# Denominators of the matrix-memory heads in 12 columns, token on the partition, spread by products

**Profiler page.** How to read it: one execution, slowest core, us unless ns; L and a number is a source line. 1 busy time by engine, 2 the same in 40 slices (tenths; PEclk the granted TensorE clock), 3 DMA queues, 4 the chain that set the end, 5 groups by cost and what they waited for, 6 DMA issues and landing times.

```text
span 1491.3 us, 28287 instructions
## 1 busy us (share of the span) xinstructions
PE 1423.1 (95%) x11458; PEld 1299.8 (87%) x11458; DVE 1090.3 (73%) x1392; ACT 326.3 (22%) x650; POOL 357.8 (24%) x304
## 2 busy tenths in 40 slices
PE   6999999999878998899999999999999999999997
PEld 6999999995433797899999999999996669999997
DVE  7977677667876647788768597769577577787764
ACT  3111102004334332321111221110202362211110
POOL 2533112000630021253321243321200002443310
PEclk9999999999987988999999999999999679999998
DMA  8443542655867102544426344445161315444142
GB/s 312 143 168 113 198 149 100 221 198 187 293 218 272 60 4 95 213 170 169 169 93 237 117 175 169 141 138 209 69 226 59 141 37 207 153 159 161 66 157 89
DMA packets 62698, 233.14 MB, mean 156 GB/s; under 512 B 9003, under 2 KB 18544, under 8 KB 45580
## 3 DMA queue, kind: packets, MB, share of 16 engines
q1 hardware_dynamic: 50426, 224.56, 42.1%
q10 hardware_dynamic: 11554, 6.37, 1.5%
q0 software_dynamic: 624, 0.87, 0.2%
HBM read 225.54 MB, written 6.10 MB: 155 GB/s over the span
## 4 chain that ended last, share of the span: by engine, by line
PE 49%; DVE 5%; POOL 2%; ACT 1%; DMA 1%; issue 1%; POOLq 0%; DVEq 0%; SPq 0%
PE psum L191 15%; PE psum L193 15%; PE psum L192 14%; DVE x L393 1%; DVE pair_hi L177 1%; DMA ring<-in_w_gu 1%; DVE ring_r L186 1%; DVE hidden_hi L389 1%; DVE rstd L297 1%; POOL hidden L305 0%; POOL hidden L307 0%; PE psum L351 0%; PE psum L2725 0%; PE psum L2656 0%; DMA ring<-in_w_cd 0%
## 5 line engine op out<-in xcount | busy, mean ns | idle before, releaser
L191 PE MATMUL psum<-x_hi_r,pair_hi 128*128 128x288 f32 x1736 | 516.5, 298 | 5.7 <-DVE up L598 2.7
L193 PE MATMUL psum<-x_hi_r,ring_r 128*128 128x288 f32 x1736 | 515.2, 297 | 0.0
L192 PE MATMUL psum<-x_lo_r,pair_hi 128*128 128x288 f32 x1608 | 474.8, 295 | 0.0
L186 DVE TENSOR_TENSOR ring_r<-ring,pair_hi 128x2048 fp32r<-128x2048 f32 (+1 forms) x127 | 340.6, 2682 | 4.3
L191 PEld LDWEIGHTS psum<-x_hi_r,pair_hi 128*128 128x128 f32 x1736 | 329.0, 190 | 8.4 <-issue 7.9
L193 PEld LDWEIGHTS psum<-x_hi_r,ring_r 128*128 128x128 f32 x1736 | 328.5, 189 | 0.0
L192 PEld LDWEIGHTS psum<-x_lo_r,pair_hi 128*128 128x128 f32 x1608 | 303.4, 189 | 0.3
L191 PE MATMUL psum<-hidden_hi_r,down_hi 128*128 128x288 f32 x704 | 208.4, 296 | 0.0
L192 PE MATMUL psum<-hidden_r,down_hi 128*128 128x288 f32 x704 | 207.7, 295 | 0.0
L193 PE MATMUL psum<-hidden_hi_r,down_r 128*128 128x288 f32 x704 | 207.0, 294 | 0.0
L177 DVE CAST pair_hi<-ring 128x2048 fp32r<-128x2048 f32 (+1 forms) x126 | 161.8, 1284 | 11.9 <-DMA ring<-in_w_gu 10.7
(11 more groups left out here) (544 smaller groups left out, 1889.8 us busy)
## 6 DMA issues: line engine op xcount, KB each, us to landing
ring<-in_w_gu SPq DMA_DIRECT2D x88, 1024.0 KB, 4.9
down<-in_w_down SPq DMA_DIRECT2D x64, 704.0 KB, 4.4
ring<-in_w_ab SPq DMA_DIRECT2D x18, 1024.0 KB, 5.2
ring<-in_w_cd SPq DMA_DIRECT2D x12, 1024.0 KB, 6.1
ring<-in_cache_k SPq DMA_DIRECT2D x32, 256.0 KB, 4.8
index_keys<-in_cache_k SPq DMA_DIRECT2D x32, 256.0 KB, 5.2
index_keys<-in_cache_i ACTq DMA_DIRECT2D x64, 64.0 KB, 2.7
eight_pages_ds<-in_cache_v SPq DMA_DIRECT2D x16, 256.0 KB, 5.3
```

The source lines that it names most:

```text
L186: return eng.tensor_tensor(lo, a, hi.bitcast(F32), ALU.subtract)
L191: pe.matmul(out, w_hi, x_hi, start=start, stop=False)
L192: pe.matmul(out, w_hi, x_lo, start=False, stop=False)
L193: return pe.matmul(out, w_lo, x_hi, start=False, stop=stop)
```

**Old kernel.**

| engine | busy, us | share |
|---|---|---|
| TensorE, products | 1423.1 | 95% |
| TensorE, weight loads | 1299.8 | 87% |
| VectorE | 1090.3 | 73% |
| ScalarE | 326.3 | 22% |
| GpSimd | 357.8 | 24% |

**Task.**

```python
def mlstm_chunk(state, inp):
...
    A = jnp.exp(D - m_j[:, :, None, :]) * jnp.einsum('bjhd,bshd->bjsh', q, k)
    sc = jnp.exp(inter - m_j)
    num = jnp.einsum('bjsh,bshe->bjhe', A, v) + sc[..., None] * jnp.einsum('bjhd,bhed->bjhe', q, C)
    den = jnp.sum(A, axis=2) + sc * jnp.einsum('bjhd,bhd->bjh', q, n)
    h = num / jnp.maximum(jnp.abs(den), jnp.exp(-m_j))[..., None]
...
yd = head_norm(hd, P['mlstm_gn'][o]).reshape(B, T, H_D * DV_D) * jax.nn.sigmoid(og.astype(F32))
```

**Modification.** For each head and token the denominator is made by products in which the scores are the stationary side and a column of ones the moving one, so that the token is on the partition and 12 columns (three token blocks by four heads) hold all denominators. The floor is transposed into 12 columns too, one ScalarE exponential pair covers it, and VectorE works on the 12 columns. The result is spread over the partitions by products with the identity (`share_spread`) and copied by ScalarE to `cacc`; VectorE multiplies each numerator by it.

```diff
--- before.py
+++ after.py
@@ -2195,7 +2195,8 @@
         n0 = spare2[0:NB, 5376:5632]
         n0t = sb("n0t", [P, NB, 2])
         tmp = sb("tmp", [P, 2, NT])
-        hd, hr = tmp[:, 0], tmp[:, 1]
+        floor_t, size_t, share_t = (tmp[:, 0, 12 * j:12 * j + 12] for j in range(3))
+        both_sizes = ((P, slice(0, 8)), (NS, slice(8, 12)))
         qdec, qsc, qn = sb("qdec", [P, 2, NS]), sb("qsc", [P, 2, NS]), sb("qn", [P, 2, NS])
         cacc = sb("cacc", [P, 4, NT])
         qk = sb("qk", [P, 4, NT])
@@ -2212,7 +2213,6 @@
         kw, kws = sb("kw", [P, 3, 256]), sb("kws", [P, 3, 256])
         wt = sb("wt", [P, 3, 4])
         guT = sb("guT", [P, 3, 4])
-        emj = cacc
         carp = sb("carp", [P, 4, NB])
         carb = sb("carb", [NB, 4])
         VB_rows = c.in_pair_hi("VB_cm", [P, 2, NB, P], 3)
@@ -2451,6 +2451,21 @@
             ln(dve.tensor_scalar(wt[:, 0:2], B[7][:, 0:8].rearrange("p (i h) -> p i h", i=2), 0.125, None, ALU.mult))
             ln(dve.tensor_scalar(wt[0:NS, 2], B[7][0:NS, 8:12], 0.125, None, ALU.mult))
 
+            dve.wait_ge(S["emj_sum"], 2)
+            dve.wait_ge(S["emj_out"], 1)
+            for step in range(3):
+                for n, cols in both_sizes:
+                    den, size = B[1][0:n, cols], size_t[0:n, cols]
+                    if step == 0:
+                        last = dve.scalar_tensor_tensor(size, den, -1.0, floor_t[0:n, cols], ALU.mult, ALU.max)
+                    elif step == 1:
+                        last = dve.tensor_tensor(size, den, size, ALU.max)
+                    else:
+                        last = dve.reciprocal(share_t[0:n, cols], size)
+                if step < 2:
+                    ln(last)
+            last.then_inc(S["emj_out"], 1)
+
             def reciprocal_rows(i):
                 dve.wait_ge(S["var_sd"], i + 1)
                 dve.reciprocal(sd_rows[i][0:8], sd_rows[i][0:8]).then_inc(S["var_rows"], 1)
@@ -2485,12 +2500,8 @@
 
             for h in range(4):
                 dve.wait_ge(S["num_sum"], h + 1)
-                dve.wait_ge(S["emj_out"], 4)
-                num, den = B[2 * h][:, 0:NT], B[2 * h + 1][:, 0:NT]
-                ln(dve.scalar_tensor_tensor(hd[:, :], den, -1.0, emj[:, h], ALU.mult, ALU.max))
-                ln(dve.tensor_tensor(hd[:, :], den, hd[:, :], ALU.max))
-                ln(dve.reciprocal(hr[:, :], hd[:, :]))
-                dve.tensor_tensor(hN[:, 4 + h], num, hr[:, :], ALU.mult).then_inc(S["h_done"], 1)
+                dve.wait_ge(S["emj_out"], 3 + h)
+                dve.tensor_tensor(hN[:, 4 + h], B[2 * h][:, 0:NT], cacc[:, h], ALU.mult).then_inc(S["h_done"], 1)
 
             def sample_state(h, bank):
                 dve.wait_ge(S["cn_sum"], h + 1)
@@ -2566,16 +2577,26 @@
                 act.wait_ge(S["var_sum"], i + 1)
                 act.activation(sd_rows[i][0:8], B[bank][0:8, 0:NT], ACT.Sqrt, scale=1.0 / P, bias=c.eps[0:8, 2:3]).then_inc(S["var_sd"], 1)
 
+            act.wait_ge(S["emj_sum"], 1)
+            for n, cols in both_sizes:
+                last = act.activation(floor_t[0:n, cols], B[0][0:n, cols], ACT.Exp, scale=-1.0)
+            last.then_inc(S["emj_out"], 1)
             deviation(0, 6)
-            for h in range(4):
-                act.wait_ge(S["emj_sum"], h + 1)
-                act.activation(emj[:, h], B[h][:, 0:NT], ACT.Exp, scale=-1.0).then_inc(S["emj_out"], 1)
+
+            def shares(*heads):
+                for h in heads:
+                    act.wait_ge(S["emj_sum"], 3 + h)
+                    act.activation(cacc[:, h], B[2 * (h % 2) + 1][:, 0:NT], ACT.Copy).then_inc(S["emj_out"], 1)
+
             for h in range(4):
                 act.activation(ymix[:, 4 + h], OG[:, h], ACT.Sigmoid).then_inc(S["gates_done"], 1)
+            shares(0, 1)
             act.wait_ge(S["kd_out"], 1)
             act.wait_ge(S["rn_sum"], 2)
             for b in range(NB):
                 act.activation(KB[:, :, b], kws[0:NS, 2].rearrange("p (h d) -> p h d", h=4), ACT.Copy, scale=bm[:, b:b + 1]).then_inc(S["kb_done"], 1)
+
+            shares(2, 3)
 
             def high_part(h):
                 act.wait_ge(ymix_made, h + 1)
@@ -2730,11 +2751,22 @@
                 pe.matmul(B[bank][:, 0:NT], head_rows[:, h], sd_rows[h // 4], start=True, stop=True).then_inc(S["var_all"], 1)
 
             pe.wait_ge(S["qsc_done"], 1)
+            pe.wait_ge(S["yc_done"], 4)
+            for i, (t0, n) in enumerate(TOK):
+                mm = pe.matmul(B[0][0:n, 4 * i:4 * i + 4], gem[:, t0:t0 + n], c.ident[0:4, 0:4], start=True, stop=True)
+            mm.then_inc(S["emj_sum"], 1)
             squares(range(4), B[6][0:8, 0:NT])
+            pe.wait_ge(S["a_done"], 4)
             for h in range(4):
-                pe.wait_ge(S["yc_done"], h + 1)
-                pe.matmul(B[h][:, 0:NT], sel[:, h], gem_rows, start=True, stop=True).then_inc(S["emj_sum"], 1)
-            pe.wait_ge(S["a_done"], 4)
+                one = c.ones[:, 0:1]
+                pe.matmul(B[1][:, h:h + 1], scT[:, 4 + h, 0:P], one, start=True, stop=True)
+                pe.matmul(B[1][:, 4 + h:5 + h], scT[:, 4 + h, P:TP], one, start=True, stop=False)
+                pe.matmul(B[1][:, 4 + h:5 + h], scT[:, 4 + h, TP:ST_COLS], one, start=False, stop=True)
+            for h in range(4):
+                if h % 2 == 0:
+                    pe.matmul(B[1][0:NS, 8 + h:10 + h], qn[:, h // 2], c.half_ones[:, 0:P:64], start=True, stop=False)
+                mm = pe.matmul(B[1][0:NS, 8 + h:9 + h], scs[:, 4 + h], c.ones[0:NS, 0:1], start=False, stop=h % 2 == 1)
+            mm.then_inc(S["emj_sum"], 1)
             for i, (t0, n) in enumerate(TOK):
                 for hp in range(2):
                     o = (i % 2) * 256 + hp * P
@@ -2745,31 +2777,41 @@
             spread(1, 7)
             pe.wait_ge(S["qsc_done"], 1)
             pe.wait_ge(S["c_loaded"], 32)
-            pe.wait_ge(S["emj_out"], 4)
+            pe.wait_ge(S["emj_out"], 1)
+
+            def share_spread(h):
+                for i, (t0, n) in enumerate(TOK):
+                    mm = pe.matmul(B[2 * (h % 2) + 1][:, t0:t0 + n], share_t[0:n, 4 * i + h:4 * i + h + 1].to_broadcast([n, P]), c.ident[0:n, 0:n],
+                                   start=True, stop=True, **sg_)
+                mm.then_inc(S["emj_sum"], 1)
+
             for hp in range(2):
                 two = (2 * hp, 2 * hp + 1)
                 if hp:
+                    for h in two:
+                        pe.wait_ge(S["emj_out"], 1 + h)
+                        share_spread(h)
                     pe.wait_ge(S["kd_out"], 1)
                     pe.wait_ge(S["var_used"], 4)
-                sides = []
                 for h in two:
                     v_ = vd[:, :, h * P:h * P + P]
-                    sides += [(h, 2 * h, v_[:, 0], v_[:, 1], v_[0:NS, 2]), (h, 2 * h + 1, c.ones[:, :], c.ones[:, :], c.ones[0:NS, :])]
-                for h, bn, l0, l1, l2 in sides:
-                    pe.matmul(B[bn][:, 0:TP], l0, scT[:, 4 + h, 0:TP], start=True, stop=False, **sg_)
-                    pe.matmul(B[bn][:, P:TP], l1, scT[:, 4 + h, TP:ST_COLS], start=False, stop=True, **sg_)
+                    pe.matmul(B[2 * h][:, 0:TP], v_[:, 0], scT[:, 4 + h, 0:TP], start=True, stop=False, **sg_)
+                    pe.matmul(B[2 * h][:, P:TP], v_[:, 1], scT[:, 4 + h, TP:ST_COLS], start=False, stop=True, **sg_)
                 if hp == 0:
                     for h in (2, 3):
                         pe.wait_ge(S["var_used"], h - 1)
                         spread(h, 6 + h % 2)
-                for h, bn, l0, l1, l2 in sides:
-                    pe.matmul(B[bn][:, TP:NT], l2, scs[:, 4 + h], start=False, stop=False, **sg_)
+                    pe.wait_ge(S["emj_out"], 2)
+                    share_spread(0)
+                    share_spread(1)
+                for h in two:
+                    pe.matmul(B[2 * h][:, TP:NT], vd[0:NS, 2, h * P:h * P + P], scs[:, 4 + h], start=False, stop=False, **sg_)
                 for b in range(NB):
                     o = TP + b * TS
                     for h in two:
-                        pe.matmul(B[2 * h][:, o:o + TS], c0t[half(h % 2), b, hp], qsc[half(h % 2), hp, b * TS:b * TS + TS], start=False, stop=True, **sg_)
-                for h in two:
-                    pe.matmul(B[2 * h + 1][:, TP:NT], c.ones[half(h % 2), :], qn[half(h % 2), hp], start=False, stop=True, **sg_).then_inc(S["num_sum"], 1)
+                        mm = pe.matmul(B[2 * h][:, o:o + TS], c0t[half(h % 2), b, hp], qsc[half(h % 2), hp, b * TS:b * TS + TS], start=False, stop=True, **sg_)
+                        if b == NB - 1:
+                            mm.then_inc(S["num_sum"], 1)
 
             def mean(h, bank):
                 pe.wait_ge(S["h_done"], h - 3)
@@ -2781,12 +2823,14 @@
             pe.wait_ge(S["padded"], 5)
             pe.wait_ge(S["h_done"], 2)
             mean(4, 0)
+            pe.wait_ge(S["emj_out"], 5)
             mean(5, 1)
```

(1 more changed line is left out.)

**Estimate beforehand.** TensorE and VectorE handing work to each other was taken as the bound, not dense TensorE. Second half at about 1214 us plus 5.3 gives 1219.4 against 1213.01, a loss of about 6 us: 1494.3 us, range 1488.5 to 1499.

**Effect.** Run time went up by 0.72%.

The changed kernel takes 1496.9 us (median of 20 runs, 1490.22 to 1502.26) against 1487.84 us for the kernel before (20 runs, 1479.89 to 1492.83). The ratio is 1.0072, with a 95% interval of 1.0055 to 1.0089, so it is slower by 8 to 13 us. Single runs of one kernel lie up to 13 us apart, more than the effect, so one profile against one other is not enough here.

What follows compares the result with a forecast made beforehand.

Steps and rivals of the forecast that it cites:

- Columns and narrow operations stand ahead of the retention heads' reciprocal: Before the retention heads' scale: columns about 4.5 us, transposes 0.7, six narrow VectorE operations 1.2; reciprocal starts about 5.8 us later.
- The ring of waits through ScalarE: Before heads 2 and 3: ScalarE copies shares and keys (3.28 us) before rounding; second half starts about 1214, not 1204.12 us.
- What was removed wins little: Three VectorE operations per head (reciprocals 7.8 us for four) and half the wide products go; little of it ends last.
- The second half in 5.3 us: Second half of the matrix-memory products on TensorE: about 5.3 us instead of 8.9, as the denominators are gone.
- The strongest way to the other side: Columns under 3 us, key copies in idle time, second half near 1205 us: wins 3.5 us, 1484.8 us; chance of faster 0.13.

**Why the prediction was right in direction and short in size.**

**The main cause.** The change makes the kernel slower by a ratio of 1.0072 (1.0055 to 1.0089), about 10 us, in two parts. At equal granted clock it costs 4.4 us: TensorE, which sets the time here, gets 6.2 us of column products and two groups of share spreads (1.9 and 3.5 us in the profile), and waits 3.1 us for VectorE at the second pair of matrix-memory heads; what was taken from it is 8.5 us of products. With nine of twelve prompt columns, the prompt share spreads and that wait all taken out, the kernel was 5.8 us faster at equal clock and lay 1.4 us below the kernel before. The other 5.6 us are clock: the mean granted clock is 0.9604 instead of 0.9650, and over 184 runs of ten kernels 0.001 of it is worth 1.22 us. Part of this is the added work itself, which ran at 0.50: all column products took 6.2 us there and 3.5 us in an execution that had them at full clock. It is not the whole: with those three parts taken out the mean clock was still 0.9613, and the kernel took 3.1 us longer than the one before (ratio 1.0022, 1.0000 to 1.0045), though it cost less at equal clock. Computing the prompt part of the removed wide denominator products again, with nobody reading it, raised the mean clock of the changed kernel to 0.9637 (by 0.0033, error 0.0010), and the kernel with more work took 1495.5 us against 1496.6, not longer within the error of 1.4.

**Columns and narrow operations stand ahead of the retention heads' reciprocal: right, with terms that missed.** The reciprocal was forecast to start 5.8 us later, and it starts 5.2 us later, counted from the product that spreads the query scale. Near agreement is partly luck. The three terms of the forecast (columns 4.5, transposes 0.7, narrow VectorE operations 1.2) add up to 6.4 and not 5.8 us, and its own price of up to 0.23 us makes 5.5 us of the 24 large column instructions alone. The columns took 6.2 us instead of 4.5, all at half clock; VectorE's narrow operations put the reciprocal back by only 0.1 us more, since it had started 0.7 us behind the squares in the kernel before too; and two groups that both kernels run ahead of the columns ran partly at full clock in that trace, the squares of the retention rows (2.96 us instead of 3.94) and the carries (0.99 instead of 1.79). The 24 prompt instructions took 0.22 us each at a granted clock of 0.50; in the run with only ScalarE's order altered, at full clock, 0.115 us. The Trainium skill ("TensorE: Matmul & The Clock Gate", section "LDWEIGHTS (loading the stationary operand)") says that a weight load costs by its columns, whatever the contraction dimension, and gives columns / 1.2 ns; for 128 columns that is an estimate of 107 ns. The full-clock trace is near it with 0.115 us for an instruction. At half clock it is about twice that, and there the measurement decides. What is moved afterwards added almost nothing: with every prompt column product moving 128 columns instead of one, the 24 instructions took 2.88 us against 2.77, both at full clock.

**The ring of waits through ScalarE: right as a mechanism, overvalued as a cost.** The forecast was that share copies and key copies on ScalarE would stand ahead of its rounding of the retention rows, so that the second pair of heads starts at 1214 us. It started at 1213.24 us, VectorE having waited 12.3 us for the first rounded row. That the two agree is luck: the execution had reached the stretch 4.9 us early, so the delay is 14.0 us and not 10. Most of it is TensorE's own instructions and the clock they ran at: with ScalarE's order altered alone the wait of 12.3 us is gone, TensorE no longer waits at the second pair, and at equal clock only 2.3 us come back (error 0.6). With the columns moved behind the scale spreads as well it was 1.7 us, the same within the errors.

**What was removed wins little: right.** Leaving the prompt part of the wide denominator products out of the kernel before gave 0.7 us at equal clock (error 0.5), as TensorE then waits for VectorE's old chain. That chain was the other half of the gain: VectorE is 8.9 us less busy after the change, yet from the means to the last scale spread the two profiles need 16.9 us before and 17.6 after, at clocks of 0.70 and 0.67, so the lighter VectorE shortened nothing there.

**The second half in 5.3 us: the step that failed.** The forecast took the second pair of heads as its old 8.9 us less the denominators. It took 7.3 us. The profile before had it at a mean clock of 0.65, its state products at full clock (32 instructions in 1.95 us); after has 0.50 throughout and needs 3.58 us for the same 32. The forecast did say that the clock would not come back behind the idle time, and gave this no price. The missing term is the clock of the whole stretch: 0.73 before, 0.62 after in the two profiles, and 5.6 us of time over all runs. Idle time, the reason given, is also not what decides it: with the 3.1 us wait gone and most small products too, the mean clock stayed at 0.9613, and with the wait kept and the wide products computed again it rose to 0.9637. Of how the clock is set the Trainium skill (same page, section "What's actually happening") says that the lower level is the default and that activity of the array releases it. Two traces agree in direction: the second pair with eight more wide instructions took 6.6 us at a clock of 0.79, without them 7.3 us at 0.50 in executions of 1490.93 and 1501.19 us. A third does not: with the three parts taken out TensorE ran through the second pair without a wait, for 7.35 us, and the clock was 0.50 all the same.

**The strongest way to the other side** had columns of under 3 us and key copies in idle time. In some executions the prompt columns did take 2.8 us, 3.5 us with the sample columns, and with ScalarE's order altered the key copies were out of the way, yet the kernel stayed 2.2 us slower at equal clock.

**What stays open.** The clock's part is shown in size, and its cause in one direction only: wide products back raise the clock. Taking them out of the kernel before lowered it by 0.0012 (error about 0.0008), which does not settle it. The four wide products that spread the floor, also gone with the change, were not tried by themselves, and the wait of TensorE at the scales stayed in every variant of the changed kernel (1.09 to 2.22 us), so it has no price of its own. The forecast of 1494.3 us was near the 1496.9 us measured, though its 6 us were all put down to work and waits, which cost 4.4: here too a part of the nearness is luck.

**What to carry to other kernels.**

A product with one column to move costs nearly its weight load here: 24 instructions with 128x128 stationary scores took 2.77 us with one column to move and 2.88 us with 128. Before wide redundant work is swapped for narrow work, ask which engine the narrow form loads (here the one that sets the time), where in its queue it stands, and whether the wide work kept the clock up: here, put back, it raised the mean from 0.9604 to 0.9637. Where the clock differs between executions, compare kernels over many runs at equal granted clock, and two traces by length times clock from a common instruction, before a difference is put down to an edit.

**What was not expected of the hardware.**

- Adding 16 wide instructions, 3.0 us at equal clock, left the time where it was within the noise (1495.5 against 1496.6 us, error 1.4), since the mean granted clock rose from 0.9604 to 0.9637.
- TensorE was busy without a wait for 7.35 us, with 45 products, and its granted clock was 0.50; one stretch of the same instructions took 46.8 us at a clock of 0.74 and 53.6 us at 0.65 in two kernels that differ only in order. Executions of the kernel before spread from 1474.58 to 1493.56 us.
